# A router as one chain of maxima, and an output projection finished by column halves

## The chip, the cores and the metric

One core of a Trainium2 chip runs the whole program. Its engines are TensorE (PE, with its weight loads shown apart as PEld), VectorE (DVE), ScalarE (ACT), GpSimd (POOL) and SyncE (SP), whose queue issues nearly all transfers to 16 DMA engines. The metric is device time in microseconds for one execution; of several runs the median counts.

## The reference

Two transformer layers run one after the other over 256 tokens of width 1024, all in float32. The first has stick-breaking attention (8 heads of 64) and a gated spatial unit (512 wide) side by side; both are normed, put together and multiplied by `w_out`. Then comes a mixture of experts:

```python
g_logits = xt @ w_router_group + b_router_group            # 4 groups
g_idx    = argmax(g_logits)                                 # one group per token
e_logits = those of the chosen group's 8 experts
top_p    = top 2 of softmax(e_logits), renormalised
combine  = softmax(g_logits)[g_idx] * top_p                 # for 2 of the 32 experts
out      = sum over experts of (silu(xt @ w_gate) * (xt @ w_up) * combine) @ w_down
```

Each of the 32 experts has three weight matrices of 1024 x 512, 2 MB each, 192 MB in all. The second layer (convolutions, a linear recurrence and an MLP of width 4096) is not touched by the change.

## The kernel before

The 256 tokens are two tiles of 128 (`TT` = 2). The kernel is written by hand, engine by engine: each engine has a block with its own instructions in a fixed order, and semaphores join them. `link(ins)` on VectorE makes the next instruction wait until `ins` has finished.

**The output projection** of the first layer (PE, lines 2030 to 2083) multiplies by `w_out` in four column quarters n of 256, for both tiles tt. The gated half runs first (`gated_product`, eight products, each adds 1 to `out1_ps`). The attention half follows. It takes the four head pairs as its inner dimension, and a product of one pair takes three matmuls, since each operand is split into a high and a low part. First all eight (n, tt) take pairs 0 to 2, then four small matmuls sum the squares of each row, then pair 3 closes the eight products in the order `OUT1_LAST` (line 429): n = 2, 3 of tile 0, n = 0, 1 of tile 0, n = 0, 1 of tile 1, n = 2, 3 of tile 1. Each adds 1 to `out1_ps`, which ends at 16. VectorE adds each half of 512 columns of each tile to the residual X as it is ready (line 1332, `x_ready` up to 8); ScalarE sums the squares of each tile (lines 866 to 869); PE transposes X (`turn_x`, line 2085), VectorE scales by the norm's gain (line 1183) and writes the normed rows HN (line 1171).

**The router.** PE makes 36 logits per token (line 2091: 4 groups, then 32 experts) and fills the time with `keep_busy(3, 5)`, five matmuls into an unused bank (line 2095, recorded at line 1879). VectorE takes the largest group (`first_max`, lines 1351 to 1357, five linked steps over 4 values), masks the expert logits by the group and adds over groups, takes the largest of the 8, strikes it out, takes the next, and writes `routed`, a 0/1 mask over 32 experts (line 1379). `r_exp_in` sends ScalarE the arguments of the exponentials, and five small steps on VectorE make the weights. PE counts, for each token, how many earlier ones are routed to the same expert (lines 2097 to 2099, triangle `before` and a matrix of ones). VectorE turns that into `rank`, with -1 where a token isn't routed (lines 1392, 1393), and compares it with 0 to 31 (line 1400) to get the 0/1 matrix `sel` of the first pack of four experts. Then come the weights by expert, `combine` (lines 1404 to 1408), and `selw` = `sel` x `combine` (line 1414).

**The first pack.** PE gathers the routed rows by multiplying HN with `sel` (`gather`, line 2112, in two halves of four column blocks), transposes `selw` (line 2119), and starts `gate_up` of expert 0 (line 2126) when VectorE has scaled both halves of the gathered rows (`take_gathered`, line 1422, `xg_ready` 2).

**The loads** are one list on SP's queue (lines 549 to 600). Six ring slots and a third place hold weights of 2 MB each. What stands around the change:

```python
            sp.wait_ge(av_done, PAIRS)
            load_part(wg_d, 1, *first[0])
            sp.wait_ge(out1_ps, 14)
            load_part(wu_d, 0, *second[1])
            load_part(wu_d, 1, *first[1])
            sp.wait_ge(out1_ps, 16)
            load_down(0, *second[2])
            load_down(1, *first[2])
            sp.wait_ge(gu_done, 1)
            load_gate_up(3, second)
```

The slots of the up-weights hold `w_out`'s first two quarters until those are used, the slots of the down-weights its last two. `gu_done` counts finished gate-and-up products, and `down_done`, for which the later loads wait in turn, finished down products.

Of the kernel before, what the change touches and what calls it, by code (L numbers as in the profile page):

```python
# [10 lines left out]
ALU = mybir.AluOpType  # L11
ACT = mybir.ActivationFunctionType
AX_X = mybir.AxisListType.X

P = 128
T = 256
# [20 lines left out]
THIRD_EXPERT = 2  # L37
BLOCK = 512
# [46 lines left out]
def build(nc, A, out):  # L85
    ctx = ExitStack()
    with ctx:
# [45 lines left out]
        iota_s = sb("iota_s", [P, SLOTS])  # L133
        gains = sb("gains", [P, 4, KC])
# [41 lines left out]
        logit = c(TT, GROUPS + EXPERTS)  # L176
        r_a, r_b, r_c = c(TT, 16), c(TT, EXPERTS), c(TT, 64)
# [251 lines left out]
        OUT1_LAST = ((2, 0), (3, 0), (0, 0), (1, 0), (0, 1), (1, 1), (2, 1), (3, 1))  # L429
# [46 lines left out]
        def _(sp):  # L476
            sp.dma_start(X[:, 0, :], x_d[:, 0, :]).then_inc(x_loaded, 16)
            sp.dma_start(X[:, 1, :], x_d[:, 1, :]).then_inc(x_loaded, 16)
            def small_loads():
# [6 lines left out]
                sp.dma_start(w_router[:, :, 0:GROUPS], by_pk(A["w_router_group"][0])).then_inc(router_loaded, 16)  # L486
                for g in range(GROUPS):
                    at = GROUPS + g * EXPERTS_PER_GROUP
                    sp.dma_start(w_router[:, :, at:at + EXPERTS_PER_GROUP], by_pk(A["w_router_expert"][0, g])).then_inc(router_loaded, 16)
                sp.dma_start(b_router[:, 0:GROUPS], A["b_router_group"][0].partition_broadcast(P)).then_inc(router_loaded, 16)  # L490
                sp.dma_start(b_router[:, GROUPS:], A["b_router_expert"][0].rearrange("g e -> (g e)").partition_broadcast(P)).then_inc(router_loaded, 16)
# [65 lines left out]
            sp.wait_ge(out1_ps, 14)  # L557
# [96 lines left out]
        def _(pool):  # L654
# [23 lines left out]
            nc.gpsimd.tensor_copy(iota_s[:, :], iota_i[:, :]).then_inc(consts, 1)  # L678
# [52 lines left out]
        def _(act):  # L731
# [418 lines left out]
        def _(dve):  # L1150
# [188 lines left out]
            dve.wait_ge(router_loaded, 16 * N_ROUTER)  # L1339
            dve.wait_ge(logits_ps, 1)  # L1340
            for tt in range(TT):
                ins = nc.vector.scalar_tensor_tensor(logit[:, tt, :], PS[:, 0, 36 * tt:36 * tt + 36], rstd[:, 8 + tt:9 + tt], b_router[:, :],
                                                     ALU.mult, ALU.add)
            link(ins)
            g_log = logit[:, :, 0:GROUPS]
            e_log = logit[:, :, GROUPS:].rearrange("p a (g e) -> p a g e", g=GROUPS)

            def over(v, n):
                return v.broadcast_to((P, TT, n))

            def first_max(values, n, top, onehot, tmp, places):

                link(nc.vector.tensor_reduce(top, values, AX_X, ALU.max))
                link(nc.vector.tensor_tensor(tmp, values, over(top, n), ALU.is_lt))
                link(nc.vector.scalar_tensor_tensor(tmp, tmp, 64.0, places, ALU.mult, ALU.add))
                link(nc.vector.tensor_reduce(place, tmp, AX_X, ALU.min))
                link(nc.vector.tensor_tensor(onehot, places, over(place, n), ALU.is_equal))

            places4 = iota_s[:, 0:GROUPS].unsqueeze(1).broadcast_to((P, TT, GROUPS))
            places8 = iota_s[:, 0:EXPERTS_PER_GROUP].unsqueeze(1).broadcast_to((P, TT, EXPERTS_PER_GROUP))  # L1360
            g_hot, g_top, tmp4 = r_c[:, :, 0:4], r_c[:, :, 4:5], r_c[:, :, 8:12]
            top1, top2, place = r_c[:, :, 5:6], r_c[:, :, 6:7], r_c[:, :, 7:8]
            hot1, hot2, tmp8, e_sel, e_rest = (r_c[:, :, 16 + 8 * k:24 + 8 * k] for k in range(5))
            first_max(g_log, GROUPS, g_top, g_hot, tmp4, places4)
            link(nc.vector.tensor_tensor(r_b.rearrange("p a (g e) -> p a g e", g=GROUPS)[:, 0], e_log[:, 0],
                                         g_hot[:, 0].unsqueeze(2).broadcast_to((P, GROUPS, EXPERTS_PER_GROUP)), ALU.mult))
            link(nc.vector.tensor_tensor(r_b.rearrange("p a (g e) -> p a g e", g=GROUPS)[:, 1], e_log[:, 1],
                                         g_hot[:, 1].unsqueeze(2).broadcast_to((P, GROUPS, EXPERTS_PER_GROUP)), ALU.mult))
            link(nc.vector.tensor_reduce(e_sel, r_b.rearrange("p a (g e) -> p a e g", g=GROUPS), AX_X, ALU.add))
            first_max(e_sel, EXPERTS_PER_GROUP, top1, hot1, tmp8, places8)  # L1370
            link(nc.vector.scalar_tensor_tensor(e_rest, hot1, -3e38, e_sel, ALU.mult, ALU.add))
            first_max(e_rest, EXPERTS_PER_GROUP, top2, hot2, tmp8, places8)

            link(nc.vector.tensor_tensor(r_a[:, :, 0:GROUPS], g_log, over(g_top, GROUPS), ALU.subtract))
            nc.vector.tensor_tensor(r_a[:, :, GROUPS:GROUPS + 1], top2, top1, ALU.subtract).then_inc(r_exp_in, 1)

# [1099 lines left out]
```

## Time and profile before

| | |
|---|---|
| median of 3 runs | 1048.51 us (1048.03 to 1048.91) |
| the profiled execution | 1048.01 us, span 1046.3 us |
| PE busy | 874.8 us (84% of the span) |
| VectorE busy | 522.4 us (50%) |
| ScalarE busy | 350.2 us (33%) |
| moved by the transfers | 299.99 MB, mean 287 GB/s |
| chain that ended last, by engine | PE 53%, DMA 32%, VectorE 10% |

Times inside the program are microseconds from the span's start. In a row of the timeline stand the start, the duration, the engine, the line of the kernel, the operation with its tiles, and the number of instructions that were merged; a bracket tells how long the engine stood idle before, and what released it. PE's matmuls are pipelined: one shows 0.28 us though the next starts 0.12 us later, and their ends are modelled. One matmul of plain float32 makes two records. The first layer with its experts ends at about 569 us; the second layer follows.

### The profile page before, as it was taken

What the parts mean: (1) busy time and instruction counts of PE and PEld (TensorE: products, weight loads), DVE (VectorE), ACT (ScalarE), POOL (GpSimd) and SP (SyncE); (2) the same over time, 40 slices, a digit from 0 to 9 for tenths busy, and PEclk for the clock granted to TensorE, in tenths of its full rate; (3) what the DMA queues carried; (4) which work ended last, traced back from release to release, by engine and by line L of the source; (5) the groups of instructions that cost most, each with busy time, mean ns of one, the idle gap of its engine ahead of it and who ended that gap; (6) DMA issues with size and microseconds to landing.
All of it is one profiled execution on the core that took longest, in us unless ns stands there. A gap on an engine that the chain in (4) does not pass through costs nothing.

```text
span 1046.3 us, 18002 instructions
## 1 busy us (share of the span) xinstructions
PE 874.8 (84%) x7849; PEld 703.9 (67%) x7849; DVE 522.4 (50%) x847; ACT 350.2 (33%) x471; POOL 122.9 (12%) x61
## 2 busy tenths in 40 slices
PE   8999989775747646485648999999999999999997
PEld 8998856342424223242324799599999999988985
DVE  4567643230211203130212699999997766544542
ACT  5755111000100000000002654577657455523521
POOL 1052000000000000000010688407010000000000
PEclk9999998986877878787879999999999999999999
DMA  9827799999999999999999556144487544465421
GB/s 340 265 86 317 324 377 428 423 427 426 428 428 429 427 430 429 428 428 428 430 427 391 162 171 199 43 161 163 158 264 245 212 165 162 162 209 193 162 80 41
DMA packets 86624, 299.99 MB, mean 287 GB/s; under 512 B 12265, under 2 KB 50597, under 8 KB 74149
## 3 DMA queue, kind: packets, MB, share of 16 engines
q1 hardware_dynamic: 86421, 299.13, 72.8%
q8 instruction: 45, 0.74, 0.3%
q14 instruction: 14, 0.11, 0.0%
q10 hardware_dynamic: 144, 0.00, 0.0%
HBM read 298.07 MB, written 1.05 MB: 286 GB/s over the span
## 4 chain that ended last, share of the span: by engine, by line
PE 53%; DMA 32%; DVE 10%; ACT 2%; issue 2%; SPq 1%; POOL 0%; DVEq 0%; ACTq 0%
DMA mem<-in_w_up 25%; PE PS L1905 12%; PE PS L1906 12%; PE PS L1907 12%; PE PS L2126 8%; DVE PS L1658 5%; DMA mem<-in_w_down 3%; PE PS L2139 3%; DMA mem<-in_w_in 2%; DMA mem<-in_w 2%; DVE ring_rest L1633 1%; PE PS L2112 1%; ACT mlp_hi L1104 1%; PE PS L1879 1%; PE PS L2152 1%
## 5 line engine op out<-in xcount | busy, mean ns | idle before, releaser
L2126 PE MATMUL PS<-mem 128*32 128x256 f32 x2048 | 157.5, 474 | 137.0 <-DMA mem<-in_w_up 136.5
L2126 PEld LDWEIGHTS PS<-mem 128*32 128x32 f32 x2048 | 82.1, 136 | 214.0 <-issue 145.5
L1907 PE MATMUL PS<-HT_hi,ring_rest 128*128 128x256 f32 x752 | 212.6, 283 | 0.0
L1907 PEld LDWEIGHTS PS<-HT_hi,ring_rest 128*128 128x128 f32 x752 | 143.6, 191 | 0.0
L1433 DVE TENSOR_TENSOR mem<-mem,PS 128x128 f32<-128x128 f32 x32 | 12.1, 379 | 262.2 <-ACT mem L882 262.2
L1905 PE MATMUL PS<-HT_hi,z_hi 128*128 128x256 f32 x432 | 122.7, 284 | 0.3 <-POOL ring_rest L698 0.3
L1906 PE MATMUL PS<-HT_rest,z_hi 128*128 128x256 f32 x432 | 122.2, 283 | 0.0
L882 ACT ACTIVATE mem<-PS 128x128 f32<-128x128 f32 x32 | 8.9, 277 | 273.4 <-PE PS L2126 273.4
L1796 DVE TENSOR_TENSOR ring_rest<-mem,mlp_hi 128x4096 fp32r<-128x4096 f32 x16 | 70.8, 4424 | 57.8 <-ACT mlp_hi L1104 57.6
L698 POOL TENSOR_TENSOR ring_rest<-mem,z_hi 128x2048 fp32r<-128x2048 f32 x19 | 87.5, 4620 | 88.3 <-DVE mem L1708 46.8
L1658 DVE SCALAR_TENSOR_TENSOR PS<-mem,CAW,PS 128x256 f32<-128x256 f32 x232 | 91.3, 481 | 0.0
L1905 PEld LDWEIGHTS PS<-HT_hi,z_hi 128*128 128x128 f32 x432 | 82.9, 192 | 1.2 <-issue 0.9
L1906 PEld LDWEIGHTS PS<-HT_rest,z_hi 128*128 128x128 f32 x432 | 82.9, 192 | 0.0
L1905 PE MATMUL PS<-HT_hi,mlp_hi 128*128 128x256 f32 x256 | 72.2, 282 | 3.2 <-ACT mem L1127 3.2
L907 ACT ACTIVATE z_hi<-mem 128x2048 fp32r<-128x2048 f32 x28 | 53.5, 1913 | 57.2 <-DMA mem<-in_w_in 57.2
L1906 PE MATMUL PS<-HT_rest,mlp_hi 128*128 128x256 f32 x256 | 72.2, 282 | 0.0
L1104 ACT ACTIVATE mlp_hi<-mem 128x4096 fp32r<-128x4096 f32 x16 | 58.0, 3627 | 40.7 <-DMA mem<-in_w 40.7
L2139 PE MATMUL PS<-mem 128*32 128x256 f32 x1024 | 64.8, 391 | 6.6 <-issue 3.9
L2139 PEld LDWEIGHTS PS<-mem 128*32 128x32 f32 x1024 | 33.2, 112 | 31.5 <-issue 9.9
L701 POOL MEMSET mem<- 128x2048 f32 x1 | 1.8, 1804 | 435.6 <-PE PS L2126 435.6
L887 ACT ACTIVATE mem<-PS 32x256 f32<-32x256 f32 x64 | 23.9, 373 | 86.6 <-PE PS L2139 86.2
L1905 PEld LDWEIGHTS PS<-HT_hi,mlp_hi 128*128 128x128 f32 x256 | 48.4, 189 | 3.6 <-issue 3.6
(352 smaller groups left out, 1765.7 us busy)
## 6 DMA issues: line engine op xcount, KB each, us to landing
mem<-in_w_gate SPq DMA_DIRECT2D x32, 2048.0 KB, 16.6
mem<-in_w_up SPq DMA_DIRECT2D x32, 2048.0 KB, 21.0
mem<-in_w_down SPq DMA_DIRECT2D x31, 2048.0 KB, 12.8
mem<-in_w SPq DMA_DIRECT2D x16, 2048.0 KB, 8.5
mem<-in_w_in SPq DMA_DIRECT2D x30, 1024.0 KB, 5.3
mem<-in_w_in SPq DMA_DIRECT2D x4, 2048.0 KB, 18.4
mem<-in_w_b_out SPq DMA_DIRECT2D x4, 1536.0 KB, 8.8
mem<-in_w_out SPq DMA_DIRECT2D x4, 1024.0 KB, 12.0
```

The lines of the kernel that those rows point to most:

```text
L698: nc.gpsimd.tensor_tensor(z_rest(n), z_raw(n), z_hi(n).bitcast(F32), ALU.subtract).then_inc(z_rest_ready, 1)
L887: ins = nc.scalar.activation(Y[SLOTS * i:SLOTS * (i + 1), D_STRIP * j:D_STRIP * (j + 1)], PS[SLOTS * j:SLOTS * (j + 1), B_DOWN + i % 2, 0: ...
L907: nc.scalar.activation(z_hi(n), z_raw(n), ACT.Copy).then_inc(z_hi_ready, 1)
L1104: nc.scalar.activation(mlp_hi[n % 4][:, :], slot[late_slot[n % 4]], ACT.Copy).then_inc(mlp_hi_ready, 1)
L1433: nc.vector.tensor_tensor(by_row(hid[:, i % 2, :]), silu[:, i % 2, :].rearrange("p (m k) -> p m k", k=STRIPS), PS[:, B_GATE + i % 2, P:2 * ...
L1658: nc.vector.scalar_tensor_tensor(to, UP[:, ch, k:k + T], CAW[:, k * KC + ch:k * KC + ch + 1], acc[:, i, :], ALU.mult, ALU.add).then_inc(ta ...
L1796: nc.vector.tensor_tensor(ring_rest[late_slot[n % 4]][:, :], slot[late_slot[n % 4]], mlp_hi[n % 4][:, :].bitcast(F32), ALU.subtract).then_ ...
L1905: nc.tensor.matmul(dst, s_hi, m_hi, start=start and n == 0, stop=False, skip_group_check=True)
L1906: nc.tensor.matmul(dst, s_hi, m_rest, start=False, stop=False, skip_group_check=True)
L1907: ins = nc.tensor.matmul(dst, s_rest, m_hi, start=False, stop=stop and n == len(terms) - 1, skip_group_check=True)
L2126: ins = nc.tensor.matmul(PS[SLOTS * j:SLOTS * (j + 1), bank, 0:2 * F_STRIP].rearrange("p (w n) -> p w n", w=2), xg[:, k, :], w[:, :, k, F_ ...
L2139: ins = nc.tensor.matmul(PS[SLOTS * j:SLOTS * (j + 1), bank, 0:D_STRIP], hT[:, SLOTS * k:SLOTS * (k + 1)], w[:, k, D_STRIP * j:D_STRIP * ( ...
```

## The change

- The router handles the four groups' expert logits and the group logits as ten rows of eight values (for each tile four rows of experts and one of groups, the latter padded with -3e38 by a memset). One `first_max` over all ten rows finds the largest of each row, one subtraction strikes it out, a second `first_max` finds the next. The group's 0/1 row then masks the result into `routed`. The logits' columns are put in the order experts, groups, and so are the loads of their weights.
- A triangle `rank_tri` with -512 on its diagonal takes the place of `before` in the rank matmuls, so that a routed token's rank comes out 512 lower than its place, and `place_iota` (0 to 31, less 512) is what it is compared with. POOL makes both at the start. The two steps that made the masked `rank` go; the first selection reads the ranks in PSUM, and a copy of them is made behind it.
- The steps for the exponentials stand ahead of the wait for the ranks, and the five steps of the weights behind the first selection.
- `keep_busy(3, 5)` becomes `keep_busy(3, 4)`.
- `gate_up` of a pack's first expert waits for the first half of the gathered rows ahead of its first four blocks, and for the second ahead of the last four.
- The attention half of the projection is done for columns 0 to 511 of both tiles (pairs 0 to 2, row sums, pair 3), and then, all four pairs at once, for columns 512 to 1023. The waits of SP, ScalarE, VectorE and `turn_x` follow.

```diff
-            sp.wait_ge(out1_ps, 14)
+            sp.wait_ge(out1_ps, 12)
@@ ScalarE
-                act.wait_ge(x_ready, 4 + 2 * tt + 2)
+                act.wait_ge(x_ready, 6 + tt + 1)
@@ POOL
+            nc.gpsimd.tensor_scalar(place_iota[:, :], iota_s[:, :], -float(NOT_ROUTED), None, ALU.add)
+            nc.gpsimd.affine_select(out=rank_tri[:, :], in_=before[:, :], compare_op=ALU.not_equal, fill=-float(NOT_ROUTED), base=0,
+                                    pattern=[[-1, P]], channel_multiplier=1).then_inc(consts, 1)
@@ VectorE
-            for tt in range(TT):
-                for i, half in enumerate((1 - tt, tt)):
-                    dve.wait_ge(out1_ps, 8 + 4 * tt + 2 * i + 2)
+            for half in range(2):
+                for tt in range(TT):
+                    dve.wait_ge(out1_ps, 8 + 4 * half + 2 * tt + 2)
...
+            link(nc.vector.memset(logit.rearrange("p (a r) e -> p a r e", a=TT)[:, :, GROUPS, GROUPS:], -3e38))
             dve.wait_ge(logits_ps, 1)
...
+            def first_max(values, top, onehot):
                 link(nc.vector.tensor_reduce(top, values, AX_X, ALU.max))
+                link(nc.vector.tensor_tensor(less, values, over(top), ALU.is_lt))
+                link(nc.vector.scalar_tensor_tensor(less, less, 64.0, places8, ALU.mult, ALU.add))
+                link(nc.vector.tensor_reduce(place, less, AX_X, ALU.min))
+                link(nc.vector.tensor_tensor(onehot, places8, over(place), ALU.is_equal))
+            first_max(logit, top1, hot1)
+            link(nc.vector.scalar_tensor_tensor(left, hot1, -3e38, logit, ALU.mult, ALU.add))
+            first_max(left, top2, hot2)
+            link(nc.vector.tensor_tensor(less, hot1, hot2, ALU.add))
...
+            for tt in range(TT):
+                nc.vector.tensor_tensor(by_group(routed[:, tt, :]), rows_of(less)[:, tt, 0:GROUPS, :],
+                                        group_hot(tt).unsqueeze(2).broadcast_to((P, GROUPS, EXPERTS_PER_GROUP)), ALU.mult).then_inc(routed_ready, 1)
...
+            link(nc.vector.tensor_tensor(gap, gap, top1.rearrange("p (a r) -> p a r", a=TT)[:, :, 0:GROUPS], ALU.subtract))
+            link(nc.vector.tensor_tensor(gap, gap, g_hot, ALU.mult))
+            nc.vector.tensor_reduce(r_a[:, :, GROUPS:GROUPS + 1], gap, AX_X, ALU.add).then_inc(r_exp_in, 1)
...
             dve.wait_ge(rank_ps, 1)
-            link(nc.vector.scalar_tensor_tensor(rank, ranks, 1.0, routed, ALU.add, ALU.mult))
-            link(nc.vector.tensor_scalar(rank, rank, -1.0, None, ALU.add))
+                ins = nc.vector.tensor_tensor(one, ranks[:, tt, 0:PACK].unsqueeze(2).broadcast_to((P, PACK, SLOTS)),
+                                              place_iota[:, :].unsqueeze(1).broadcast_to((P, PACK, SLOTS)), ALU.is_equal)
             link(ins)
             dve.sem_inc(sel_ready, 1)
+            nc.vector.tensor_copy(rank, ranks)
             dve.wait_ge(r_exp, 1)
...
+                ins = nc.vector.tensor_scalar(left.rearrange("p (a r) e -> p a (r e)", a=TT)[:, tt, :], hot2_rows[:, tt, :],
+                                              r_a[:, tt, 9:10], None, ALU.mult)
@@ TensorE
-            for n in range(4):
-                for tt in range(TT):
+            for tt in range(TT):
+                for n in range(2):
                     out1_product(n, tt, slice(0, 3))
...
-            for n, tt in OUT1_LAST:
-                out1_product(n, tt, slice(3, PAIRS)).then_inc(out1_ps, 1)
-            turn_x("ffn", (x_ready, 6), (x_ready, 8))
+            for tt in range(TT):
+                for n in range(2):
+                    out1_product(n, tt, slice(3, PAIRS)).then_inc(out1_ps, 1)
+            pe.wait_ge(att_x, 4)
+            for tt in range(TT):
+                for n in range(2, 4):
+                    out1_product(n, tt, slice(0, PAIRS)).then_inc(out1_ps, 1)
+            turn_x("ffn", (x_ready, 7), (x_ready, 8))
...
-            keep_busy(3, 5)
+            keep_busy(3, 4)
-            nc.tensor.matmul(PS[:, 1, 0:EXPERTS], before[:, :], routed[:, 0, :], start=True, stop=True)
+            nc.tensor.matmul(PS[:, 1, 0:EXPERTS], rank_tri[:, :], routed[:, 0, :], start=True, stop=True)
...
                 for k in range(KC):
+                    if rows_turned is not None and k % 4 == 0:
+                        pe.wait_ge(xg_ready, rows_turned + k // 4)
...
-                if i == 0:
-                    pe.wait_ge(xg_ready, 2 * pack + 2)
```

## Rows read from the trace of the kernel before

**Rows 1.** The page's second part: transfer rate in 40 equal slices of the span.

```profile
GB/s 340 265 86 317 324 377 428 423 427 426 428 428 429 427 430 429 428 428 428 430 427 391 162 171 199 43 161 163 158 264 245 212 165 162 162 209 193 162 80 41
```

**Rows 2.** Windows: length, busy times by engine, then clock, transfer share, GB/s.

```profile
110.00:112.00 2.00, 2.00 (x19) 2.00 (x19) 0.00 (x0) 0.00 (x0) 0.00 (x0) 1.00 0.09 33
...
136.00:138.00 2.00, 2.00 (x44) 1.23 (x40) 0.16 (x1) 0.28 (x1) 0.00 (x0) 1.00 0.06 25
...
150.00:200.00 50.00, 44.59 (x546) 27.48 (x550) 12.42 (x29) 5.60 (x16) 0.00 (x0) 0.86 1.01 426
```

**Rows 3.** Timeline of SP's queue, 95 to 175 us.

```profile
114.78 0.80 SPq L535 DMA_DIRECT2D mem<-in_w_up  x2
115.63 1.03 SPq L535 DMA_DIRECT2D mem<-in_w_down  x2
137.52 0.33 SPq L532 DMA_DIRECT2D mem<-in_w_gate  x1
```

**Rows 4.** The chain that ended last, 111 to 138 us: start, us, what.

```profile
115.35 0.12 PE PS L1907
...
133.80 3.71 PE PS L2126 x64
```

**Rows 5.** Timeline of TensorE's matmuls, 111 to 140 us.

```profile
115.31 2.17 PE L1897 MATMUL PS<-ident,X 128*128 128x128 f32 x16
...
121.45 5.94 PE L1879 MATMUL PS<-masks,ident 128*128 128x512 f32 x10
127.22 0.30 PE L2097 MATMUL PS<-mem,masks 128*128 128x32 f32 x2
...
129.18 3.84 PE L2112 MATMUL PS<-mem,HN 128*128 128x128 f32 x32 [0.99 <-DVEq L1403]
132.85 0.38 PE L2119 MATMUL PS<-ident,mem 128*128 128x128 f32 x2
133.80 6.47 PE L2126 MATMUL PS<-mem 128*32 128x256 f32 x116 [0.57 <-DVE mem L1422]
```

**Rows 6.** Timeline of VectorE, 96 to 140 us.

```profile
112.82 0.17 DVE L1160 RECIPROCAL rstd<-rstd 128x2 f32<-128x2 f32 x1 [7.62 <-ACT rstd L864]
...
121.75 0.42 DVE L1342 SCALAR_TENSOR_TENSOR mem<-PS,rstd,b_router 128x36 f32<-128x36 f32 x2 [0.52 <-PE PS L2091]
...
125.61 0.17 DVE L1355 SCALAR_TENSOR_TENSOR mem<-mem,iota_s 128x16 f32<-128x16 f32 x1
125.81 0.17 DVE L1356 TENSOR_REDUCE mem<-mem 128x2 f32<-128x16 f32 x1
...
126.71 0.29 DVE L1379 TENSOR_TENSOR mem<-mem 128x32 f32<-128x32 f32 x2
...
128.08 0.22 DVE L1392 SCALAR_TENSOR_TENSOR mem<-PS,mem 128x64 f32<-128x64 f32 x1 [0.20 <-PE PS L2099]
...
128.57 0.49 DVE L1400 TENSOR_TENSOR mem<-mem,iota_s 128x128 f32<-128x128 f32 x2
...
133.05 0.69 DVE L1422 TENSOR_TENSOR mem<-PS,gains 128x512 f32<-128x512 f32 x1 [1.10 <-PE PS L2112]
```

**Rows 7.** Groups of VectorE, 121 to 160 us, shapes apart: busy, mean ns, idle.

```profile
L1433 DVE TENSOR_TENSOR mem<-mem,PS 128x128 f32<-128x128 f32 x4 | 1.5, 377 | 11.2 <-ACT mem L882 11.2
...
L1486 DVE TENSOR_REDUCE extra_row<-mem 1x16 f32<-1x512 f32 x1 | 0.7, 673 | 0.0
...
L1400 DVE TENSOR_TENSOR mem<-mem,iota_s 128x128 f32<-128x128 f32 x2 | 0.5, 287 | 0.0
...
L1369 DVE TENSOR_REDUCE mem<-mem 128x16 f32<-128x64 f32 x1 | 0.3, 260 | 0.0
```

**Rows 8.** Timeline of TensorE's weight loads, 126 to 140 us.

```profile
127.06 0.36 PEld L2097 LDWEIGHTS PS<-mem,masks 128*128 128x128 f32 x2 [0.50 <-DVE mem L1379]
```

**Rows 9.** Timeline of POOL, 0 to 80 us.

```profile
3.36 0.29 POOL L665 TENSOR_SCALAR_AFFINE_SELECT masks<-masks 128x128 f32<-128x128 f32 x1
```

**Rows 10.** A window as in the second group.

```profile
122.00:124.00 2.00, 2.00 (x3) 0.67 (x2) 1.69 (x11) 0.00 (x0) 0.00 (x0) 0.50 1.05 451
```

More of the change, by code:

```diff
@@ L37 @@
 THIRD_EXPERT = 2
+ROUTER_ROWS = GROUPS + 1
+NOT_ROUTED = 2 * T
 BLOCK = 512
@@ L175, in build @@
         c = carver(a0 + D, third_at)
-        logit = c(TT, GROUPS + EXPERTS)
-        r_a, r_b, r_c = c(TT, 16), c(TT, EXPERTS), c(TT, 64)
+        logit, hot1, hot2, left, less = (c(TT * ROUTER_ROWS, EXPERTS_PER_GROUP) for _ in range(5))
+        r_a, tops = c(TT, 16), c(3, TT * ROUTER_ROWS)
         routed, combine, rank = c(TT, EXPERTS), c(TT, EXPERTS), c(TT, EXPERTS)
@@ L1344, in _ @@
             link(ins)
[L1345 to L1351, printed above, removed]
-                link(nc.vector.tensor_reduce(top, values, AX_X, ALU.max))
[L1354 to L1375, printed above, removed]
-            link(nc.vector.tensor_tensor(tmp8, hot1, hot2, ALU.add))
@@ L1378, in _, with over @@
[L1378 to L1381 removed]
+            def over(v):
+                return v.unsqueeze(2).broadcast_to((P, TT * ROUTER_ROWS, EXPERTS_PER_GROUP))
@@ new lines, in rows_of @@
+            def rows_of(v):
+                return v.rearrange("p (a r) e -> p a r e", a=TT)
+            places8 = iota_s[:, 0:EXPERTS_PER_GROUP].unsqueeze(1).broadcast_to((P, TT * ROUTER_ROWS, EXPERTS_PER_GROUP))
+            top1, top2, place = (tops[:, n, :] for n in range(3))
+            def first_max(values, top, onehot):
+                link(nc.vector.tensor_reduce(top, values, AX_X, ALU.max))
+                link(nc.vector.tensor_tensor(less, values, over(top), ALU.is_lt))
+                link(nc.vector.scalar_tensor_tensor(less, less, 64.0, places8, ALU.mult, ALU.add))
+                link(nc.vector.tensor_reduce(place, less, AX_X, ALU.min))
+                link(nc.vector.tensor_tensor(onehot, places8, over(place), ALU.is_equal))
@@ new lines, in _, with select_places @@
+            nc.vector.tensor_reduce(r_a[:, :, GROUPS:GROUPS + 1], gap, AX_X, ALU.add).then_inc(r_exp_in, 1)
+            def select_places(e0, n_experts, tt):
+                return (v[:, tt, 0:n_experts * SLOTS].rearrange("p (e s) -> p e s", e=n_experts) for v in (sel, selw))
+            dve.wait_ge(rank_ps, 1)
+            ranks = PS[:, 1, 0:TT * EXPERTS].rearrange("p (a e) -> p a e", a=TT)
+            for tt in range(TT):
+                one, _ = select_places(0, PACK, tt)
+                ins = nc.vector.tensor_tensor(one, ranks[:, tt, 0:PACK].unsqueeze(2).broadcast_to((P, PACK, SLOTS)),
+                                              place_iota[:, :].unsqueeze(1).broadcast_to((P, PACK, SLOTS)), ALU.is_equal)
@@ L1412, in _ @@
+            link(ins)
+            for tt in range(TT):
+                ins = nc.vector.tensor_tensor(by_group(combine[:, tt, :]), rows_of(less)[:, tt, 0:GROUPS, :],
+                                              group_hot(tt).unsqueeze(2).broadcast_to((P, GROUPS, EXPERTS_PER_GROUP)), ALU.mult)
+            link(ins)
             for tt in range(TT):
```

64 lines of the change are left out of this document (32 added, 32 removed).

## The prediction

> **What bounds the kernel now.** The page's strip of transfer rates came first [rows 1]: the program is two layers, and through the 32 experts of the first one it moves 423 to 430 GB/s slice after slice, the highest of the run. The reader should see a plateau, and ahead of it slices at 86 to 377. The windows [rows 2] put edges on it: the rate falls to nothing twice just ahead of the plateau, once at 110 us (33 GB/s) and once at 136 us (25), and from 150 us on it stays at 426 with the transfer engines wholly busy. So from the second hole on the experts' weights are the bound, and whatever happens earlier counts only by the moment at which the second hole ends. The queue that issues the loads [rows 3] shows what ends each. At 114.78 the two up-weights go out when the products of the first layer's output projection let their slots go; at 137.52 expert 3's gate-weights go out, and the chain of waits [rows 4] has right ahead of it 3.71 us of TensorE's line 2126, the gate-and-up product of expert 0 (`gu_done` 1). The four loads of 114.78 and 115.63 are the last that can be issued ahead of that product, for no slot is free before it.
>
> Then I followed TensorE [rows 5] and VectorE [rows 6] back from 133.80, where that product starts, in order of time. Projection matmuls take 0.12 us each in the chain [rows 4]; the transposes for the next norm stand at 115.31; the router logits reach VectorE at 121.75; then come ten records of filler matmuls (`keep_busy`, 121.45, 5.94 us) while VectorE does the router; the rank matmuls at 127.22; the gather at 129.18, 3.84 us; two transposes of the weighted selection at 132.85; the gate-and-up at 133.80. Every piece from the logits on is a serial chain, and a microsecond out of it is a microsecond out of the program. Nothing behind it gives it back: the loads queue without a hole and the second layer starts from the last expert.
>
> **The projection in column halves.** The 24 closing matmuls (pair 3 of all eight products) become 12 for the first half, ahead of 48 for the second; the sum of matmuls is the same 96, so the end at 115.31 stays. Pair 3's operands are wanted some 4 us earlier than before, which VectorE's list has room for: it stood idle 7.62 us ahead of 112.82 [rows 6]. The last residual add still waits for the last matmul, in both orders, so the transposes, the squares on ScalarE (its waits 7 and 8 in place of 6 and 8) and the logits keep their place; earlier adds are covered by the 48 matmuls. What moves is the load queue: its wait for 12 in place of 14 falls 48 x 0.12 = 5.76 us ahead of the end, not 6 x 0.12, so the up-weights go out at about 109.75, 5.0 us sooner. Queued behind that wait are the other up-weight and the two down-weights, which wait for 16 as before (115.6) and lose nothing. The four loads of 2.10 MB ended about 136.0 [rows 2], 21.2 us behind their issue; now that is 131.0. The next load hangs on `gu_done` 1 all the same. The first hole shrinks by 5 us and the second grows by as much, less what the chain gains. Worth: nothing.
>
> **The router list.** Before, from logits at 121.75 to both `routed` masks done at 127.00 (126.71 + 0.29), the list takes 5.25 us [rows 6]. Small linked steps come each 0.20 us after the last (125.61, 125.81). The new list has ten steps of the two `first_max`, one to strike out the maximum, one to add the masks, all over 160 elements. A 128-element instruction takes 287 ns [rows 7], a 16-element one 0.17 us [rows 6]: 1.0 ns per element, so 160 take 0.32 us, and with the 0.035 us between linked steps 0.355. The sum: logits 0.45, twelve steps 4.26, `routed` 0.29, together 5.00, so 0.25 us sooner. Fewer but longer steps nearly cancel. No row has a reduce of 160 into 20. The nearest are 512 into 16 at 673 ns (1.0 ns per element, as taken, for it too runs along neighbouring elements) and 64 into 16 at 260 ns, a strided one, some 0.1 us more per reduce by its rate: four reduces, 0.4 us, and the list would end 0.15 later than now. The memset of the two padding blocks lies in VectorE's wait for the logits; were that cover gone it would cost one small step, 0.20.
>
> **Filler and rank.** One filler matmul (two records) less ends PE's filler about 0.9 us sooner, at 126.5, ahead of the masks (126.75). Before, the weights of the first rank matmul were loaded at 127.06, released by VectorE [rows 8], and only the matmul itself, at 127.22, stood behind the filler. So the filler cost about 0.1 us, not the 0.39 between 127.00 and the drawn end of 127.39. I take 0.1; the ends of matmuls are modelled, so up to 0.3 is left open. The range for list, filler and rank together is -0.15 to +0.55, taken +0.35.
>
> **Selection out of the ranks.** The two steps that turn ranks into masked ranks (128.08 to 128.57) go, since the triangle now puts a routed token 512 below an unrouted one: 0.49 us. The two selects (0.49 us, at 128.57) now read PSUM. For no charge: 64 elements from PSUM took 0.22 (128.08), what the rate above gives from SBUF. Against: 128 elements with a PSUM operand at line 1433 took 377 ns, against 287 at line 1400 from SBUF [rows 7], though the strides differ too. I take none, by the nearer row, and 0.09 for each of two as the other end: 0.31 to 0.49. The work on `r_exp_in` now stands ahead of the wait for ranks, four short steps of 0.7 us, in the time that the rank matmuls take.
> The Trainium skill, "VectorE: DVE Perf Modes", section "The TRN2 errata", speaks against this edit: its table charges a PSUM source 120 cycles where an SBUF source is charged 58. By it the selects would cost an estimated 0.06 us more each, and the whole gain would be 1.4 us instead of 1.5; the row at 128.08 shows next to nothing of it.
>
> **Gate-and-up in two halves.** Before, it waited for both halves of the gathered rows: the second scaling started at 133.05, took 0.69, and PE went on at 133.80. Now it starts on the first half as soon as PE is free, behind the transposes at 132.85, two records 0.11 apart, so at about 133.1: 0.70 us. The second half is there some 0.7 us later, and the first half's matmuls last 1.86 (64 records in 3.7 us, 133.80 to 137.52). By the transposes' drawn end it is 0.55. The condition: VectorE's first scaling must be done by the gather's end, and now a longer list stands ahead of it. From the select on: a copy 0.20, five steps 1.00, two pairs over 80 elements at 0.42 (as the pair at 121.75), masks 0.33, weighted selects 0.49, scaling 0.69: 3.1 to 3.55, against 3.67 from gather start to the transposes. The room is 0.1 to 0.5; an overrun counts one to one, and with 0.4 the gain here is 0.3. Range 0.3 to 0.75.
>
> **Edits with nothing on the path.** POOL makes two more constants at the start, each about 0.29 us as the one of [rows 9], while every reader is still waiting for weights; without that cover 0.6 us. Router weights load in another column order, with the same loads. In later packs the split wait lies under the transfers.
>
> **The sum.** 0.35 + 0.49 + 0.70 = 1.54 us; by the ends 0.45 to 1.8. The profiled execution took 1048.01 us (span 1046.3), so 1046.5; it lies 0.5 below the median 1048.51, for which that makes **1047.0**.
>
> **The rivals.**
> *A, the hole closes:* if an early up-weight let later loads through, the five microseconds would come off the end as well: 1048.5 - 5.0 - 1.5 = 1042. For it: the hole at 110 is plain to see. Against: the chain has line 2126 right ahead of 137.52. It decides if any load goes out between 116 and 136. Chance 0.05.
> *B, the list gives it back:* reduces at the strided price, selects at the PSUM price and the first scaling late at once: gain 0.45, 1048.1. For it: every one of these lies under 0.4 us from the taken value. Chance 0.15.
> *C, slower, the clock:* the granted clock had already halved (0.50) at 122 to 124 [rows 10], behind the router's narrow matmuls, and came back during the filler. With a fifth of the filler gone, and PE idle until the masks come, it could halve again under the gather and the gate-and-up, whose end ran at 1.00 [rows 2]. At 1.2 in place of 2.4 GHz the gather's 3.84 doubles at most, and so may the 3.7 behind it: +3.8 to +7.5 less 1.5, that is 1050.8 to 1054.5. Against: the idle stretch ahead of the gather is no longer than now (1.65 us from 126.5 to 128.15; before 1.8, from 127.39 to 129.18). It decides by the granted clock between 126 and 136. Chance 0.05.
> The Trainium skill, "TensorE: Matmul & The Clock Gate", section "Part 1: The HAM clock gate", has the slow state as the default that activity lifts, which is the mechanism of C; the rows at 122 to 124 agree as far as they go.
> *D, the change is not what it says:* if the projection's order lengthened PE's work or made it wait for pair 3, the end at 115.31 would move; 96 matmuls stay 96. Part of B's chance.
>
> **How the numbers follow.** A measurement of this kernel can tell about 0.2%, 2.1 us. The forecast (gain 0.45 to 1.8) has 0.75: it lies within that bound, close enough to its edge that the spread of the runs (1048.03 to 1048.91) and PE's modelled ends carry 0.16 of it past. Faster: 0.16 + A's 0.05, so 0.21. Slower: C, 0.05. The same: 0.59 + B's 0.15, so 0.74. The range goes from 1045.9 (the upper end of the gain and 0.8 for the spread) to 1048.6 (B and the spread), and leaves out A and C.
>
> **What would show it.** Right: up-weights issued near 109.8; loads idle from about 131 to 137.5; expert 3's gate-weights issued at 136.0; twelve router steps near 0.355; masks done by 126.8; gather near 128.15; gate-and-up under 0.3 us behind the transposes; the plateau unchanged. Wrong: a clock under 1.00 between 126 and 136, reduces over 0.4, weighted selects or the first scaling later than the gather's end, a load issued between 116 and 136, or a hole in the plateau.

## The result, and the profile after

The changed kernel takes 1045.20 us (median of 20 runs, 1043.19 to 1048.56); the kernel before, in 20 runs shared with it, 1048.02 (1046.41 to 1050.23). The ratio is 0.9973 [0.9964, 0.9982], so 2.8 us less, with an interval of 1.9 to 3.8. The prediction had 1.54 us and its likeliest case within 0.2%; the gain is larger. The profiled execution of the changed kernel took 1046.53 us, span 1044.8.

First the strip of transfer rates on its page, beside [rows 1]:

```profile
GB/s 340 265 86 317 400 306 427 427 428 425 427 428 428 430 427 428 430 428 428 430 428 390 162 176 194 48 162 161 161 256 247 215 167 164 162 206 197 162 80 41
```

The plateau of the experts is the same, so the gain lies ahead of it. SP's timeline of the changed kernel, beside [rows 3]:

```profile
109.50 0.80 SPq L538 DMA_DIRECT2D mem<-in_w_up  x2
...
115.27 0.82 SPq L538 DMA_DIRECT2D mem<-in_w_down  x2
...
136.91 0.33 SPq L535 DMA_DIRECT2D mem<-in_w_gate  x1
```

The up-weights go out 5.3 us earlier than before, and expert 3's gate-weights, the load that ends the hole, only 0.61 earlier. The windows of this execution show why (stretch in us; its length and PE's busy time with its count; PEld, DVE, ACT, POOL; granted clock; DMA share; GB/s):

```profile
122.00:124.00 2.00, 2.00 (x3) 0.79 (x3) 1.79 (x8) 0.00 (x0) 0.00 (x0) 0.50 0.96 410
124.00:126.00 2.00, 2.00 (x3) 0.67 (x2) 1.76 (x10) 0.00 (x0) 0.00 (x0) 0.50 1.05 451
126.00:128.00 2.00, 2.00 (x7) 0.96 (x5) 0.45 (x4) 0.21 (x1) 0.00 (x0) 0.75 1.01 434
...
132.00:134.00 2.00, 2.00 (x28) 1.57 (x30) 1.36 (x3) 0.69 (x2) 0.00 (x0) 1.00 0.08 33
134.00:136.00 2.00, 2.00 (x44) 1.18 (x36) 0.00 (x0) 0.98 (x1) 0.00 (x0) 1.00 0.00 0
```

Two things are to be seen: the loads are through by 132 and the hole waits all the same; and the granted clock stays at 0.50 (1.2 in place of 2.4 GHz) for longer than in the profile of before [rows 10]. VectorE's timeline of the same execution, beside [rows 6]:

```profile
121.94 0.42 DVE L1350 SCALAR_TENSOR_TENSOR mem<-PS,rstd,b_router 128x36 f32<-128x36 f32 x2 [0.91 <-PE PS L2112]
122.39 0.24 DVE L1365 TENSOR_REDUCE mem<-mem 128x10 f32<-128x80 f32 x1
122.66 0.24 DVE L1366 TENSOR_TENSOR mem<-mem 128x80 f32<-128x80 f32 x1
...
125.68 0.29 DVE L1383 TENSOR_TENSOR mem<-mem 128x32 f32<-128x32 f32 x2
...
128.60 0.49 DVE L1401 TENSOR_TENSOR mem<-PS,place_iota 128x128 f32<-128x128 f32 x2 [2.08 <-PE PS L2120]
...
131.57 0.49 DVE L1431 TENSOR_TENSOR mem<-mem 128x128 f32<-128x128 f32 x2
131.98 0.69 DVE L1439 TENSOR_TENSOR mem<-PS,gains 128x512 f32<-128x512 f32 x1
133.07 0.69 DVE L1439 TENSOR_TENSOR mem<-PS,gains 128x512 f32<-128x512 f32 x1 [0.41 <-PE PS L2133]
```

The list runs over 80 elements, not 160. Its twelve steps take 3.29 us (122.39 to 125.68), and from the logits to both masks it is 4.03 us, where the kernel before took 5.25. Then VectorE waits for the ranks. TensorE shows for what, beside [rows 5]:

```profile
121.64 6.33 PE L1896 MATMUL PS<-masks,ident 128*128 128x512 f32 x8
...
127.81 0.30 PE L2118 MATMUL PS<-mem,rank_tri 128*128 128x32 f32 x2
...
129.20 3.84 PE L2133 MATMUL PS<-mem,HN 128*128 128x128 f32 x32 [0.43 <-DVEq L1404]
132.87 0.38 PE L2140 MATMUL PS<-ident,mem 128*128 128x128 f32 x2
133.19 4.09 PE L2149 MATMUL PS<-mem 128*32 128x256 f32 x72
```

Eight filler records at the low clock last 6.33 us, to 127.97, while the masks were there at 125.97: in this execution the filler, not the list, sets when the ranks start. Another execution of the changed kernel (g2_after, the same code) has the filler at full clock:

```profile
114.94 2.17 PE L1914 MATMUL PS<-ident,X 128*128 128x128 f32 x16
...
120.80 3.68 PE L1896 MATMUL PS<-masks,ident 128*128 128x512 f32 x8
125.16 0.41 PE L2118 MATMUL PS<-mem,rank_tri 128*128 128x32 f32 x2 [0.68 <-DVE mem L1383]
...
126.66 3.84 PE L2133 MATMUL PS<-mem,HN 128*128 128x128 f32 x32 [0.43 <-DVEq L1404]
130.33 0.38 PE L2140 MATMUL PS<-ident,mem 128*128 128x128 f32 x2
130.64 7.12 PE L2149 MATMUL PS<-mem 128*32 128x256 f32 x128
```

Here the bracket names VectorE's masks (line 1383) as what the ranks wait for. The kernel before, in a further execution (b1_before), had the low clock for as long as the changed kernel's profiled execution:

```profile
114.66 2.17 PE L1897 MATMUL PS<-ident,X 128*128 128x128 f32 x16
...
121.17 7.24 PE L1879 MATMUL PS<-masks,ident 128*128 128x512 f32 x10
128.25 0.30 PE L2097 MATMUL PS<-mem,masks 128*128 128x32 f32 x2
...
130.20 3.84 PE L2112 MATMUL PS<-mem,HN 128*128 128x128 f32 x32 [0.99 <-DVEq L1403]
134.83 5.39 PE L2126 MATMUL PS<-mem 128*32 128x256 f32 x96 [0.56 <-DVE mem L1422]
```

So the stretch from the transposes of X to the issue of expert 3's gate-weights must be cut at the same points in each. Every entry is the difference of two starts in such rows (us); the masks count from the end of their row:

| | before, profiled | before, b1 | before, g1 | after, profiled | after, g2 |
|---|---|---|---|---|---|
| clock at 0.50 | 120.9 to 124.3 | 119.8 to 126.6 | 130.5 to 133.9 | 120.2 to 127.0 | never |
| transposes to first router step | 6.44 | 6.82 | 6.14 | 6.87 | 6.14 |
| first step to masks | 5.25 | 5.25 | 5.26 | 4.03 | 4.02 |
| masks to rank matmul | 0.22 | 1.52 | 0.05 | 1.84 | 0.06 |
| rank matmul to gather | 1.96 | 1.95 | 2.06 | 1.39 | 1.50 |
| gather to gate-and-up | 4.62 | 4.63 | 6.25 | 3.99 | 3.98 |
| gate-and-up to the issue | 3.72 | 3.72 | 3.72 | 3.72 | 3.73 |
| **stretch** | **22.21** | **23.89** | **23.48** | **21.84** | **19.43** |

Two further profiles of the changed kernel (f0_again, a1_after) give 19.43 each, one more of the kernel before (b2_before) 23.90. Read in pairs: the two profiled executions differ by 0.37 only, because the list's 1.22 went into 1.62 more of waiting behind a slow filler, and the router's narrow matmuls took 0.43 more. At the same long low clock (b1 against after) it is 2.05: 0.90 in list and filler together, 0.56 in the selection, 0.64 in the gate-and-up, 0.05 given back ahead of the list. The filler ends last there in both kernels (ranks 1.52 and 1.84 behind the masks), so the 0.90 is what one filler matmul less gives, and the list's 1.22 is hidden. At full clock, g1's pieces up to its gather and those of the first profile of before behind it make 21.85, which is 2.42 above g2: list 1.24, filler nothing (ranks 0.05 and 0.06 behind the masks), selection 0.56, gate-and-up 0.64. The 2.78 between the first profile of before and g2 also holds what the low clock cost there (0.30 in the narrow matmuls, 0.16 behind the masks). What follows the issue (the span less the issue's time) lasts 907 to 910 us in all these profiles, of either kernel, and its scatter of some 3 us is larger than any edit: the stretch shows the edits, the spans don't. The start of the transposes scatters too: 114.66 to 116.54 in the four profiles of before, 114.94 to 115.07 in the four of the changed kernel, but 116.77 and 116.45 in f1 and f3 below, whose code is the changed kernel's up to there.

### The profile page after: what moved, and what is told of

Same layout as the page of the kernel before. It is cut to its first block, busy times and chain, and to the rows that moved or that the text cites. A ratio compares the mean times of both kernels' runs of the same rounds, so it can differ in the third digit from the quotient of the medians.

```text
span 1044.8 us, 18000 instructions
## 1 busy us (share of the span) xinstructions
PE 874.3 (84%) x7847; PEld 708.3 (68%) x7847; DVE 522.1 (50%) x842; ACT 350.3 (34%) x471; POOL 123.6 (12%) x63
## 4 chain that ended last, share of the span: by engine, by line
PE 51%; DMA 31%; DVE 13%; issue 2%; ACT 2%; SPq 1%; DVEq 0%; ACTq 0%
DMA mem<-in_w_up 26%; PE PS L1922 12%; PE PS L1923 11%; PE PS L1924 11%; PE PS L2149 8%; DVE PS L1675 7%; PE PS L2162 3%; DMA mem<-in_w_down 2%; DMA mem<-in_w 2%; DVE ring_rest L1650 2%; DMA mem<-in_w_in 1%; PE PS L2133 1%; ACT mlp_hi L1110 1%; PE PS L1896 1%; DVE mem L1738 1%
## 5 line engine op out<-in xcount | busy, mean ns | idle before, releaser
L2149 PE MATMUL PS<-mem 128*32 128x256 f32 x2048 | 157.3, 475 | 139.1 <-DMA mem<-in_w_up 139.1
L2162 PE MATMUL PS<-mem 128*32 128x256 f32 x1024 | 62.6, 382 | 6.3 <-issue 3.4
```

Source lines behind the costliest of these rows:

```text
L2149: ins = nc.tensor.matmul(PS[SLOTS * j:SLOTS * (j + 1), bank, 0:2 * F_STRIP].rearrange("p (w n) -> p w n", w=2), xg[:, k, :], w[:, :, k, F_ ...
L2162: ins = nc.tensor.matmul(PS[SLOTS * j:SLOTS * (j + 1), bank, 0:D_STRIP], hT[:, SLOTS * k:SLOTS * (k + 1)], w[:, k, D_STRIP * j:D_STRIP * ( ...
```

## The experiments

**The projection's order alone, and everything else.** e1_projection is the kernel before with the column halves; e2_old_projection is the changed kernel without them.

```diff
-            sp.wait_ge(out1_ps, 14)
+            sp.wait_ge(out1_ps, 12)
...
-            for n, tt in OUT1_LAST:
-                out1_product(n, tt, slice(3, PAIRS)).then_inc(out1_ps, 1)
+            for tt in range(TT):
+                for n in range(2):
+                    out1_product(n, tt, slice(3, PAIRS)).then_inc(out1_ps, 1)
+            pe.wait_ge(att_x, 4)
+            for tt in range(TT):
+                for n in range(2, 4):
+                    out1_product(n, tt, slice(0, PAIRS)).then_inc(out1_ps, 1)
```

> The kernel before with the new order of the output projection alone (column halves, with the waits of SP, ScalarE, VectorE and the transposes that go with it). Theory T1 (the whole gain lies in the serial chain from the logits to the first gate-and-up, and its largest term is the router list, 1.2 us instead of the 0.25 that I forecast): the up-weights go out near 109.5, the loads then idle from about 131 to 139, expert 3's gate-weights go out within 0.3 us of 137.5, and the time stays within 0.1% of before. Rival T2 (the transfers begun 5 us sooner are worth something): 0.1 to 0.25% faster than before, with the plateau's later loads issued sooner than the chain explains.

> The changed kernel with the projection in its old order. T1: as fast as the changed kernel, 0.2 to 0.3% faster than before (ratio 0.997 to 0.998), up-weights at about 114.7, loads idle twice again (from 110 and from 136), expert 3's gate-weights as early as in the changed kernel. T2: at most 0.1% faster than before.

e1 took 1048.46 us, ratio 1.000 [0.9991, 1.0009]; its stretch is 22.22, as before (22.21). In this execution the transposes start only at 116.45, so the issue lies behind the 137.5 that was expected. Its SP timeline:

```profile
110.88 0.80 SPq L535 DMA_DIRECT2D mem<-in_w_up  x2
...
138.67 0.33 SPq L532 DMA_DIRECT2D mem<-in_w_gate  x1
```

and its windows ahead of that issue:

```profile
134.00:136.00 2.00, 1.44 (x24) 0.82 (x26) 0.69 (x1) 1.56 (x2) 0.00 (x0) 1.00 0.06 25
136.00:138.00 2.00, 2.00 (x45) 1.17 (x37) 0.00 (x0) 0.11 (x1) 0.00 (x0) 1.00 0.00 0
```

The loads are early, and 25 and 0 GB/s then flow until `gu_done` lets the next one go. e2 took 1046.45, 0.9979 [0.9969, 0.9990], with the changed kernel's stretch at the long low clock (21.82 against 21.84). The order changes nothing in the stretch, and the runs show no gain from it within some 0.9 us either way; rival A (the hole closes) is out.

**The list at the length that the prediction had reckoned with.** e3_twenty_rows lets both `first_max` run over twenty rows of eight; the ten added rows hold zeros and nobody reads them.

```diff
+        LIST = 2 * TT * ROUTER_ROWS
-                return v.unsqueeze(2).broadcast_to((P, TT * ROUTER_ROWS, EXPERTS_PER_GROUP))
+                return v.unsqueeze(2).broadcast_to((P, LIST, EXPERTS_PER_GROUP))
...
-            first_max(logit, top1, hot1)
+            first_max(w_logit, top1, w_hot1)
```

> The changed kernel with the two passes of maxima over twenty rows of eight (160 elements), ten of them padding, which is the size that I had reckoned with by mistake. T1: each linked step 0.355 us instead of 0.272, masks done 5.0 us behind the first router step instead of 4.03, reduces of 160 at 0.32 us and not at 0.42; where the filler ends ahead of the masks the chain is 1.0 us longer than in the changed kernel, and the time 0.1 to 0.2% faster than before instead of 0.27%. Rival T3 (the list's length doesn't matter, since the filler always ends last): the same time as the changed kernel.

It took 1045.90 us, 0.9979 [0.9970, 0.9989]. VectorE's groups by line in e3 (tiles, shapes, count, then busy us and mean ns), and below the same view of the changed kernel:

```profile
L1373 DVE SCALAR_TENSOR_TENSOR list_less<-list_less,iota_s 128x160 f32<-128x160 f32 x2 | 0.7, 325 | 0.1
L1374 DVE TENSOR_REDUCE mem<-list_less 128x20 f32<-128x160 f32 x2 | 0.6, 320 | 0.1
```

```profile
L1401 DVE TENSOR_TENSOR mem<-PS,place_iota 128x128 f32<-128x128 f32 x2 | 0.5, 286 | 2.1 <-PE PS L2120 2.1
L1366 DVE TENSOR_TENSOR mem<-mem 128x80 f32<-128x80 f32 x2 | 0.5, 241 | 0.1
L1368 DVE TENSOR_REDUCE mem<-mem 128x10 f32<-128x80 f32 x2 | 0.5, 236 | 0.1
```

160 elements take 320 to 325 ns, 80 take 236 to 241, and a reduce no more than the rest. With 160 the list lasts 5.03 us, which is the prediction's 5.00; its rate was right and its count of elements wrong. The stretch grew by 1.00 (20.43 against 19.43, both at full clock). The run times alone don't part e3 from the changed kernel (0.9973).

**The old list in the changed kernel.** h1_old_list keeps the other edits and takes the group first, then the masked experts, as the kernel before does.

```diff
-            first_max(logit, top1, hot1)
-            link(nc.vector.scalar_tensor_tensor(left, hot1, -3e38, logit, ALU.mult, ALU.add))
-            first_max(left, top2, hot2)
+            first_max(g_log, GROUPS, g_top, g_hot, tmp4, places4)
...
+            first_max(e_sel, EXPERTS_PER_GROUP, top1, hot1, tmp8, places8)
+            link(nc.vector.scalar_tensor_tensor(e_rest, hot1, -3e38, e_sel, ALU.mult, ALU.add))
+            first_max(e_rest, EXPERTS_PER_GROUP, top2, hot2, tmp8, places8)
```

> The changed kernel with the old router list (groups first, then the chosen group's experts) and everything else of the change: projection order, ranks with the triangle, selection out of PSUM, late weights, four filler matmuls, split gate-and-up. T1 (the list is the largest term): the masks come 5.25 us behind the first router step instead of 4.03, and with the clock at 1.00 the stretch from the transposes of X to expert 3's gate-weights is 20.5 us instead of 19.3; the time is 1.2 us more than that of the changed kernel in the same job. Where the clock halves, the filler hides it and the two agree. Rival T5 (the list counts for little, and ranks, selection and gate-and-up give most): within 0.5 us of the changed kernel.

1045.54 us, 0.9978 [0.9969, 0.9987]; list 5.26, stretch 20.65:

```profile
121.15 0.42 DVE L1348 SCALAR_TENSOR_TENSOR mem<-PS,rstd,b_router 128x36 f32<-128x36 f32 x2 [0.20 <-PE PS L2099]
...
126.12 0.29 DVE L1385 TENSOR_TENSOR mem<-mem 128x32 f32<-128x32 f32 x2
```

A short drop of the clock (121.1 to 124.6) lay under the list there and cost nothing (ranks 0.05 behind the masks). Against 19.43 the list alone is worth 1.22. By the runs it is 0.84 us above the changed kernel of the same job (g2, 1044.70), less than the 1.2 expected, with intervals that overlap; so the stretch prices the list, the run times don't.

**The gate-and-up waiting for both halves.** e4_gate_whole:

```diff
-                    if rows_turned is not None and k % 4 == 0:
-                        pe.wait_ge(xg_ready, rows_turned + k // 4)
+                if i == 0:
+                    pe.wait_ge(xg_ready, 2 * pack + 2)
```

> The changed kernel with the gate-and-up of a pack's first expert waiting for both halves of the gathered rows, as before. T1: gate-and-up starts 0.75 us behind the end of the gather again instead of 0.2, expert 3's gate-weights go out 0.55 us later than in the changed kernel for the same clock, and the time is 0.2% faster than before. If the split were hidden: the same time as the changed kernel.

1045.92 us, 0.9975 [0.9962, 0.9988], an interval that doesn't part it from the changed kernel. Its TensorE rows do:

```profile
130.33 0.38 PE L2140 MATMUL PS<-ident,mem 128*128 128x128 f32 x2
131.28 7.11 PE L2147 MATMUL PS<-mem 128*32 128x256 f32 x128 [0.57 <-DVE mem L1439]
```

The transposes start at the same 130.33 as in g2, and the product 0.64 later (131.28 against 130.64), behind VectorE's second scaling; the stretch is 20.06, 0.63 longer.

**The number of fillers.** Each changes one number of the changed kernel (f3 drops the call); f0_again changes nothing.

```diff
-            keep_busy(3, 4)
+            keep_busy(3, 2)
```

> The changed kernel once more, beside the three with other amounts of filler. Its time is 0.2 to 0.35% under before. The profile tells which of two cases it met: clock at 1.00 throughout from 117 us to the gate-and-up (then about 19.4 us from the transposes of X to the issue of expert 3's gate-weights, and the masks end last), or clock halved in between (then 20.5 to 21.7 us, and the filler ends last).

> The changed kernel with two filler matmuls instead of four. Theory F1 (with the short list it is the filler that ends last wherever the clock halves, and less of it costs nothing): 0 to 0.15% faster than the changed kernel, rank matmuls 0.1 us behind the masks, gather still at 1.00. Rival F2 (the filler is what brings the clock back ahead of the gather): in the executions where the clock halves, the gather's 3.84 us grow towards 7.7 and the time is 0 to 0.3% slower than the changed kernel.

> The changed kernel with the five filler matmuls of before. F1: up to 0.86 us slower than the changed kernel at half clock (two records of 0.43), so 0.05 to 0.1%; 0.2% faster than before. If the clock never halves: 0.4 us slower, since five at full clock take 4.3 us, a little more than the list. F2: the same as the changed kernel or faster.

> The changed kernel without filler. F1: as with two. F2: TensorE idles 4 us and the gather and the gate-and-up run at half clock in every execution: gather 5 to 7.7 us, gate-and-up 5.4 to 7.4, so 3 to 7 us slower than the changed kernel, slower than before by up to 0.4%.

> The changed kernel with three filler matmuls instead of four. If the clock stays at 1.00: 19.4 us for the stretch, as with four, for the masks end last. If it halves ahead of the filler: the filler ends 0.86 to 1.7 us sooner than with four, but the clock may come back only under the gather, as with two filler matmuls (gather 6.5 us), and the stretch is 20 to 23.5 us. F1 expects a time at or under that of the changed kernel (0.996 to 0.997 of before), F2 0.997 to 0.999.

| fillers | us | ratio | stretch in the profile | clock at 0.50 | gather |
|---|---|---|---|---|---|
| none (f3) | 1047.13 | 0.9989 [0.9980, 0.9998] | 21.93 | 122.5 to 132.8 | 5.71 |
| two (f1) | 1046.03 | 0.9987 [0.9976, 0.9997] | 23.48 | 121.8 to 135.5 | 6.49 |
| three (f4) | 1045.33 | 0.9977 [0.9966, 0.9987] | 19.42 | 121.2 to 124.6 | 3.84 |
| four (f0) | 1043.78 | 0.9962 [0.9949, 0.9974] | 19.43 | never | 3.84 |
| five (f2) | 1043.65 | 0.9965 [0.9951, 0.9978] | 19.43 | never | 3.84 |

TensorE in f1, and below it in f3:

```profile
123.37 3.76 PE L1896 MATMUL PS<-masks,ident 128*128 128x512 f32 x4
127.77 0.63 PE L2118 MATMUL PS<-mem,rank_tri 128*128 128x32 f32 x2 [0.63 <-DVE mem L1383]
...
129.89 6.49 PE L2133 MATMUL PS<-mem,HN 128*128 128x128 f32 x32 [0.34 <-DVEq L1404]
```

```profile
126.68 0.63 PE L2117 MATMUL PS<-mem,rank_tri 128*128 128x32 f32 x2 [4.20 <-DVE mem L1383]
...
128.80 5.71 PE L2132 MATMUL PS<-mem,HN 128*128 128x128 f32 x32 [0.34 <-DVEq L1404]
```

With two, the clock fell ahead of the filler, stayed low through it, and the gather takes 6.49 in place of 3.84: a gather at half clock, as rival C feared. The 0.63 us that PE stands idle ahead of the ranks doesn't explain it by itself, for g2 has 0.68 there with the clock at 1.00 throughout. Without filler PE stands idle 4.20 us and the gather takes 5.71; by the runs none is the slowest. From three on the gather ran at full clock in these profiles, and no count beats four. Each is one profile, and those of f1 (1049.60 us) and f3 (1049.19) are the slowest executions of theirs, so they show what can happen, not how often.

F1 missed: two fillers made the kernel slower, and five cost nothing at full clock. F2 was right about two and five, and asked too much of none: the clock was back at 132.8, ahead of the gate-and-up, and the time stayed under that of before. With three, the low clock lay under the filler and the stretch was 19.42 all the same, where 20 to 23.5 had been expected. Each ratio is against the runs of the kernel before on the same chip, for f4 other ones than for the rest; f0's five runs are the fastest set of the changed kernel (0.9962, a little below what was expected, against 0.9973 and 0.9971).

**More wide work between the two tiles' logits.** s1_between puts one 256-column filler there.

```diff
+                if tt == 0:
+                    keep_busy(3, 1, 256)
```

> The changed kernel with one more filler matmul of 256 columns between the router logits of the two tiles. S1 (wider work among the narrow logits keeps the clock up): clock at 1.00 throughout, the stretch 0.43 us longer than at its best, 19.7 us, and a narrower spread of times at about the changed kernel's median. S2 (it only adds work): 0.4 us more than the changed kernel, with the clock halving as often.

1045.15 us, 0.9967 [0.9955, 0.9978], no better than the changed kernel in the same runs (0.9971). The clock fell all the same (0.50 from 121.4 to 124.8), and the stretch was 20.60.

**Both kernels again, unchanged.**

> The kernel before, once more, for its granted clock from 117 to 137 us. T6 (the rest of the gain is a matter of the clock, which halves in this stretch in some executions of either kernel and costs the changed kernel more): if the clock stays at 1.00, the stretch from the transposes to expert 3's gate-weights is 21.3 us instead of 22.05. If it halves again: 22.0 to 22.1 as in the two profiles seen.

> The changed kernel a third time, beside the others of this job. T1 and T6: 19.3 us for the stretch with the clock at 1.00, about 21.7 where it halves, 0.2 to 0.4% under before.

> The kernel before, one more look. T6 (the clock takes more from the kernel before): the stretch from the transposes of X to expert 3's gate-weights is 22.0 us or more, with the clock halved somewhere between 119 and 134 us. If the clock stays at 1.00 throughout: 21.7 us, which speaks against T6.

> The same look at the kernel before again: T6 expects 22.0 us or more for the stretch; with the clock at 1.00 throughout it would be 21.7.

> The changed kernel, one more look. 19.4 us for the stretch if the clock stays at 1.00, up to 21.8 if it halves ahead of the filler. T6 expects the first more often than for the kernel before.

g1_before took 1048.41, 0.9998 [0.9989, 1.0007]; g2_after 1044.70, 0.9971 [0.9961, 0.9980]; b1, b2 and a1, one execution each, 1047.27, 1049.03 and 1045.40. In g1, the slowest of its eleven runs (1051.15), the clock held until 130.5 and fell under the gather, here in the windows:

```profile
124.00:126.00 2.00, 2.00 (x6) 0.76 (x4) 1.69 (x10) 0.00 (x0) 0.00 (x0) 1.00 1.01 434
...
130.00:132.00 2.00, 2.00 (x14) 2.00 (x13) 1.05 (x6) 0.00 (x0) 0.00 (x0) 0.63 1.03 442
132.00:134.00 2.00, 2.00 (x12) 2.00 (x11) 0.69 (x1) 0.00 (x0) 0.00 (x0) 0.52 1.03 434
```

and in TensorE's rows:

```profile
127.53 0.41 PE L2097 MATMUL PS<-mem,masks 128*128 128x32 f32 x2 [1.05 <-DVE mem L1379]
...
129.59 5.46 PE L2112 MATMUL PS<-mem,HN 128*128 128x128 f32 x32 [0.99 <-DVEq L1403]
```

With five fillers at full clock the ranks wait for VectorE's masks, and not for the filler. The gather took 5.46 us, so the kernel before did by itself, in one of four profiles, what rival C feared of the changed one; the 22.0 to 22.1 expected for a halved clock was too little. Over four profiles each, the stretch has a mean of 23.37 before (22.21, 23.48, 23.89, 23.90) and 20.03 after (21.84 and three times 19.43). The clock halved in all four of before and in one of four of after. The eight executions themselves average 1048.87 and 1045.13 us, 3.7 apart, so these profiles overstate the 2.8 of the runs.

## Why the prediction fell short

**What failed is one term of "The router list":** it took every step "over 160 elements", though ten rows of eight are 80. Its own rate gives 0.24 us for 80, with the 0.035 between steps 0.275 each; 0.274 was measured. The list came 1.22 us sooner in place of 0.25. With the right count the list is 0.45 + 12 x 0.275 + 0.29 = 4.04, 1.21 sooner, and the masks stand at 125.8, ahead of the 126.5 at which its own filler ends. So the same working gives 0.9 + 0.49 + 0.70 = 2.1 us where the filler ends last and 1.21 + 0.49 + 0.70 = 2.4 where it doesn't; 2.05 and 2.42 were measured at like clock. Both lie inside the 1.9 to 3.8 of the runs; e3 and h1 price the list from both sides. Of the 1.8 us between 1047.0 and 1045.20 another 0.5 is the base: the three runs that it started from had a median of 1048.51, the twenty 1048.02. The fear of a dearer reduce, one of rival B's three conditions, was for a strided one: these aren't strided, and cost what the other steps cost.

**The other steps.** *Projection:* right in the queue (109.50 for 109.75) and in the worth, nothing that the stretch shows; the loads idle until the gate-and-up is done. *Selection:* 0.49 forecast, 0.46 to 0.57 read from the rows; no run takes it back alone, but h1, with the old list, has it too (1.49 from ranks to gather, against 1.95 to 2.06 before). The Trainium skill, "VectorE: DVE Perf Modes", section "The TRN2 errata", charges a PSUM source 120 cycles and an SBUF source 58; here the select takes 286 ns from PSUM (line 1401) where it took 287 from SBUF [rows 7], so the measurement decides against an added charge in this place. *Gate-and-up:* 0.70 forecast, 0.64 measured; the first scaling was done ahead of the gather's end (131.98 + 0.69 = 132.67, against transposes at 132.87). *Filler:* for the 0.1 taken, nothing at full clock (g1 and g2; f2 with five has the same stretch) and 0.90 at the long low clock. *Plateau:* unchanged. *Its signs:* one sign of being wrong, a clock under 1.00 behind 126, came (0.50 until 127.0); and the gather near 128.15 doesn't follow from its own terms, which give 128.34 (129.18 less 0.35 and 0.49).

**What it had not considered** is that the clock of this stretch is not the same from one execution to the next. It took the short halving of [rows 10] as the kernel's own, and feared another only as rival C. At a long halving the filler ends last in both kernels, and the 0.90 of one filler matmul is what remains; without one, the list's whole 1.22 counts and the filler nothing. The first profiles of the two kernels, a mild one of before and a bad one of after, differ by 0.37 us in this stretch, where the runs differ by 2.8.

**What stays open.** List, filler, selection and gate-and-up account for 2.05 to 2.42 us at like clock, and the interval starts at 1.9, so they are enough for it; what fills the rest, up to the 2.8 of the medians, is not shown. Whether the changed kernel also meets the low clock less often, or starts the transposes late less often, is not settled: four profiles each can be chance. But for g1, the halving began in the narrow router matmuls or within about 0.1 us of their drawn end, ahead of the router list; and e2, h1, s1 and f4 showed it too, e3, e4 and f2 not.

## What to carry to other kernels

Multiply out the shape of every new tile from the constants in the code before pricing its instructions: here a factor of two in one element count hid the largest term. When linked small steps are merged, the fixed part of each (here 0.24 less 0.08 for 80 elements, and 0.035 between steps: some 0.19 us) is what is saved, and the elements are cheap (1.0 ns each). Two things that run side by side, here list and filler, must both be priced: only the one that ends last counts, and here the clock decided which. Where TensorE's clock can halve in the stretch under study, profile several executions of both kernels and cut them at the same points before saying what an edit gave.

## What was not expected of the hardware

The same program ran the same stretch in 19.43 us three times and in 21.84 once, and the one before in 22.21 to 23.90, with nothing different but the granted clock: 1.00 throughout, or 0.50 for 3 to 7 us that begin in the router's narrow matmuls or, in g1, 0.9 us into the gather. Filler matmuls, whose results nobody reads, were worth more than their time: with two of them the gather took 6.49 us (f1), with three to five 3.84, in one profile each, and the runs of one chip put two 2.3 us above four (1046.03 and 1043.78). The Trainium skill, "TensorE: Matmul & The Clock Gate", section "Part 1: The HAM clock gate", has the slow state as the default that activity lifts; f1 and f3, with less filler and the longest low stretches, agree with it.
